# Lifts of the DeltaNet inverse shared by two engines, with key units, page sums and weight parts placed anew around them

## The chip, the cores and the metric

The kernel runs on the 8 cores of one Trainium2 chip, as one program per core. Each core takes one of the 8 blocks of 128 prompt tokens with all tokens before it, and one of the 8 sample rows; the cores don't talk to each other. The time is device microseconds of the slowest core. Engines are named as in the profile: PE is TensorE, DVE VectorE, ACT ScalarE, POOL GpSimd, SP SyncE (here the one that issues nearly all plain DMAs).

## The reference, cut to what matters

One decoder layer with two branches on the same input projection `proj = rms(x) @ w_in`, 12 blocks of 512 columns and a small one:

```
aq, ak, av, az, bq, bk, bv, bz, bb, ba, ga, gb = split(proj)
# branch A: differential attention, rotary, per head p0 - lam * p1; the sample row over 32 pages
#           of cached keys and values plus its own key
# branch B: q, k, v = silu(short_conv(bq, bk, bv)); chunked gated DeltaNet
lmat = where(strict, (k*beta) @ k.T * decay, 0);  amat = lmat + eye
sol  = triangular_solve(amat, rhs)      # per chunk and head
scan over chunks: S -> S * gl + kg.T @ (u - w @ S)
out = x + (sigmoid(ga) * (o_a @ w_up_a) + sigmoid(gb) * (o_b @ w_up_b)) @ w_out
```

The kernel uses chunks of 128 tokens. Outputs are y, keys and values, convolution tails and the DeltaNet state, for prompt and sample. All is float32; products of the large projections are made as three float32r products of high and low parts.

## The kernel before, in words

**Weights.** `w_in` streams as units of 128 x 512 (block n, row group k of 8), in the order BK, AQ, BQ, BV, AV, AK, then the blocks of the own tokens only. SP loads them into a ring of six (`wraw`, `WRING` = 6, L394). For BK, BV, AV and AK a unit is split: `whi` by ACT (`weights_hi`, L643), `wlo = wraw - whi` by POOL (`weights_lo`, L383). `whi` and `wlo` hold one block. `RIDING` is 6: the first six units of a block sit in the ring while the block before is still multiplied.

**Sample units.** `sample_unit(n, k)` (L1446) multiplies the sample's column by a raw weight unit: four matmuls with one stationary column. Its end signals `raw_used`. `raw_used` lets ACT write `whi` of that unit (the unit of the block before has been multiplied by then, as the sample unit stands behind it in program order) and lets SP reload the ring slot.

**TensorE's order around the change.** Features 4 to 7 of block BV (`features`, `feature_unit`, L1453); with feature 7, a sample unit of AV rides behind each of its first six units. Then eight `value_tile`s of AV with the transposes of the convolved values between, `qgram` (L1686) in tile 5, and after two units of tile 6 `running_sums(OWN, 2)` (L1505), which waits for `qk_done`. In value tile 7, the last, sample units of AK ride behind the first six units. Then the lifts: for stage 0 to 3, `lift(stage, 0)`, `lift(stage, 1)`, two units of `key_tile(0)`. Then for each of 8 chunks the scan (`scan_r` at L1713, `scan_w`, `scan_s`), with the next key tile's units and, from chunk 3, the cached values' products (L1741) between.

**The inverse.** The 32 systems (8 chunks x 4 heads, 128 x 128) are inverted in two parts. VectorE inverts the 128 diagonal blocks of 32 x 32 at once, one column per step (`invert(j)`, L1159 and L1160, j from 0 to 30; `invert_start` loads the blocks into PSUM). The result X goes to DRAM and comes back in another order (`xd_dram`, then `Xc`, four DMAs), VectorE transposes it to `Yc` (L1207). The lifts then combine 32-blocks to 64 (stages 0 and 1: L1663 to L1668, two groups G of 16 systems, small 32 x 32 matmuls) and 64-blocks to 128 (stages 2 and 3: L1670, L1672, 64 x 64). After each stage ACT copies the PSUM results out (`lift` of ACT, L773 to L785) and signals `lift_evac`; the next stage of that group waits for it. ACT also copies the four diagonal blocks of `Yc` (L814, `yd_done`), which stage 3 waits for. `xf_done` says that VectorE has put the 32-blocks where stage 1 writes beside them (L1213 to L1215, both groups).

**Convolution.** For feature f, VectorE scales the projection (`evac(f)`, L943), ACT makes the fourth tap (`tap3`, L665), VectorE three more (`conv_taps`, L950), ACT the tanh (L672), VectorE the silu (`conv_silu`, L959).

**Pages.** The sample's scores over 16 gathers of cached keys: POOL gathers (L532) and multiplies by the query (`score(g)`, L553), VectorE sums (`scores(g)`, L1106). Pages 4 to 9 are summed ahead of inversion steps 8, 12, 16, 20, 24 and 28 (`SCORE_STEPS`), 10 and 11 after the inversion. From g = 9 the products share one buffer, so each waits for the sum before. Then VectorE makes QK (L1193) and L1196, which is where `qk_done` stands; pages 12 to 15 are multiplied and summed on VectorE alone. SP reloads X only once page 12 is summed, since that page lies in its place.

## Time and profile before

| | |
|---|---|
| median of 3 runs | 494.53 us (492.88 to 497.94) |
| profiled execution | 493.74 us |
| its span, slowest core (0) | 492.2 us |
| spans of the 8 cores | 482.0 to 492.2 us |
| PE busy | 446.6 us (91%) |
| DVE busy | 282.9 us (57%) |
| ACT busy | 162.5 us (33%) |
| POOL busy | 148.6 us (30%) |
| chain that ended last | PE 65%, DVE 17%, DMA 6%, issue 6% |

The profile is one execution on the slowest core. "Busy" is recorded time of instructions; a busy PE says nothing of its clock, which stands as PEclk, the share of 2.4 GHz that was granted. A wait is listed as engine, its line, what released it, total us, times and longest.

### The profile page before, as it was taken

What the parts mean: (1) busy time and instruction counts of PE and PEld (TensorE: products, weight loads), DVE (VectorE), ACT (ScalarE), POOL (GpSimd) and SP (SyncE); (2) the same over time, 40 slices, a digit from 0 to 9 for tenths busy, and PEclk for the clock granted to TensorE, in tenths of its full rate; (3) what the DMA queues carried; (4) which work ended last, traced back from release to release, by engine and by line L of the source; (5) the groups of instructions that cost most, each with busy time, mean ns of one, the idle gap of its engine ahead of it and who ended that gap; (6) DMA issues with size and microseconds to landing.
All of it is one profiled execution on the core that took longest, in us unless ns stands there. A gap on an engine that the chain in (4) does not pass through costs nothing.

```text
span 492.2 us, 9753 instructions; the slowest of 8 cores (482.0 to 492.2 us)
## 1 busy us (share of the span) xinstructions
PE 446.6 (91%) x3595; PEld 317.5 (65%) x3595; DVE 282.9 (57%) x542; ACT 162.5 (33%) x327; POOL 148.6 (30%) x110
## 2 busy tenths in 40 slices
PE   1999899979899977996989999999967999999997
PEld 1777674658788646884669888887635455554453
DVE  2793478606889988885620188555611676741210
ACT  3860263247532342431382313222202234422010
POOL 0000000376576398847521221443520110010000
PEclk9999999989999997997985699999988999999999
DMA  7872006681015143416731300344694999912001
GB/s 174 275 217 64 25 0 168 176 235 33 15 31 161 44 104 112 128 49 211 170 88 44 108 0 1 95 154 140 129 310 186 263 323 257 353 48 67 2 2 44
DMA packets 30703, 61.61 MB, mean 125 GB/s; under 512 B 11448, under 2 KB 11840, under 8 KB 30656
## 3 DMA queue, kind: packets, MB, share of 16 engines
q1 hardware_dynamic: 26048, 44.20, 31.3%
q0 software_dynamic: 4608, 16.78, 11.1%
q8 instruction: 30, 0.49, 0.4%
q14 instruction: 17, 0.14, 0.1%
HBM read 58.31 MB, written 2.67 MB: 124 GB/s over the span
## 4 chain that ended last, share of the span: by engine, by line
PE 65%; DVE 17%; DMA 6%; issue 6%; ACT 3%; POOL 2%; DVEq 1%; SPq 0%; ACTq 0%; POOLq 0%
PE ps L1453 24%; PE ps L1759 7%; PE ps L1446 5%; DVE big L950 4%; DMA pages<-in_cache_v,ridx 4%; PE ps L1943 3%; PE ps L1922 3%; DVE kwork L1160 2%; DVE ps L1159 2%; DVE sc L1106 2%; PE ps L1604 2%; PE ps L1476 2%; PE ps L1741 2%; PE ps L1589 2%; PE ps L1860 2%
## 5 line engine op out<-in xcount | busy, mean ns | idle before, releaser
L519 POOL TENSOR_TENSOR sm<-sm,half 128x8 f32<-128x8 f32 (+3 forms) x18 | 23.3, 1297 | 161.3 <-DVE sm L968 62.9
L1453 PE MATMUL ps<-whi,xhi 128*128 128x512 f32 x128 | 58.5, 457 | 3.7 <-POOL wlo L383 3.7
L1453 PE MATMUL ps<-xhi,whi 128*128 128x512 f32 x128 | 54.3, 424 | 6.1 <-DVE wlo L383 6.1
L1453 PE MATMUL ps<-wlo,xhi 128*128 128x512 f32 x128 | 53.5, 418 | 0.0
L1453 PE MATMUL ps<-whi,xlo 128*128 128x512 f32 x128 | 53.3, 416 | 0.0
L1453 PE MATMUL ps<-xlo,whi 128*128 128x512 f32 x128 | 51.5, 402 | 0.0
L1453 PE MATMUL ps<-xhi,wlo 128*128 128x512 f32 x128 | 51.4, 402 | 0.0
L383 POOL TENSOR_TENSOR wlo<-wraw,whi 128x512 fp32r<-128x512 f32 x24 | 35.9, 1524 | 25.3 <-ACT whi L643 25.2
L950 DVE SCALAR_TENSOR_TENSOR big<-vmem,cst,big 128x1024 f32<-128x1024 f32 x24 | 38.0, 1583 | 2.8 <-ACT utail L666 0.6
L1453 PEld LDWEIGHTS ps<-whi,xhi 128*128 128x128 f32 x128 | 26.0, 203 | 14.7 <-issue 10.4
L1453 PEld LDWEIGHTS ps<-xhi,whi 128*128 128x128 f32 x128 | 25.0, 195 | 13.7 <-issue 9.3
L532 POOL DMA_INDIRECT pages<-in_cache_v,ridx x16 | 16.5, 1029 | 51.7 <-PE ps L1741 33.8
L1759 PE MATMUL ps<-wmem,xmem 128*128 128x512 f32 x64 | 30.8, 623 | 0.0
L1453 PEld LDWEIGHTS ps<-wlo,xhi 128*128 128x128 f32 x128 | 26.0, 203 | 6.3
L1453 PEld LDWEIGHTS ps<-whi,xlo 128*128 128x128 f32 x128 | 26.4, 206 | 4.1
L1453 PEld LDWEIGHTS ps<-xlo,whi 128*128 128x128 f32 x128 | 24.9, 194 | 5.7
L1446 PE MATMUL ps<-wraw,xcol 128*1 128x128 f32 x512 | 23.0, 271 | 6.0 <-DMA wraw<-in_w_chunks 5.2
L1453 PEld LDWEIGHTS ps<-xhi,wlo 128*128 128x128 f32 x128 | 25.0, 195 | 4.4
L1446 PEld LDWEIGHTS ps<-wraw,xcol 128*1 128x1 f32 x512 | 8.5, 81 | 25.9 <-issue 24.6
L967 DVE TENSOR_REDUCE sm<-kwork 128x8 f32<-128x512 f32 x9 | 6.1, 682 | 29.0 <-ACT kwork L837 28.9
L553 POOL TENSOR_TENSOR prod<-pages,qB 128x1024 f32<-128x1024 f32 x8 | 20.5, 2558 | 6.2 <-DVE sc L1106 6.1
L1759 PEld LDWEIGHTS ps<-wmem,xmem 128*128 128x128 f32 x64 | 12.0, 198 | 14.3 <-issue 14.3
(372 smaller groups left out, 865.7 us busy)
## 6 DMA issues: line engine op xcount, KB each, us to landing
wraw<-in_w_chunks SPq DMA_DIRECT2D x48, 256.0 KB, 3.8
wmem<-in_w_chunks SPq DMA_DIRECT2D x16, 512.0 KB, 11.2
big<-in_xT SPq DMA_DIRECT2D x8, 512.0 KB, 9.8
wraw<-in_w_chunks SPq DMA_DIRECT2D x8, 512.0 KB, 7.6
big<-in_w_out SPq DMA_DIRECT2D x8, 512.0 KB, 8.2
big<-in_w_up_b SPq DMA_DIRECT2D x4, 512.0 KB, 11.3
xmem<-in_w_up_a SPq DMA_DIRECT2D x4, 512.0 KB, 11.9
ld_dram<-big SPq DMA_DIRECT2D x32, 16.0 KB
```

The source lines that it names most:

```text
L383: ops.tensor_tensor(wlo[:, k, :], raw(n, k), whi[:, k, :].bitcast(F32), ALU.subtract).then_inc(s[lo_signal(n)[0]], 1)
L519: return nc.gpsimd.tensor_tensor(dst, src, n, ALU.pow).then_inc(signalled(signal), 1)
L532: nc.gpsimd.indirect_dma_start(page_buffer(g) if name == "cache_k" else pages[:, slot, :], None, a[name], bass.IndirectOffsetOnAxis(ap=rid ...
L553: nc.gpsimd.tensor_tensor(products(g).rearrange("p (a n) -> p a n", a=TPR), pages[:, g % PAGE_RING, :].rearrange("p (a n) -> p a n", a=TPR ...
L950: ins = V.scalar_tensor_tensor(yv, ub[:, f % 2, tap:tap + SEQ], convw[:, AH + f, tap:tap + 1], yv, ALU.mult, ALU.add)
L1106: V.tensor_reduce(sc[:, TPR * g:TPR * g + TPR, :].rearrange("p a e -> p (a e)"), products(g).rearrange("p (e d) -> p e d", d=DH), AX_X, AL ...
L1159: link(V.tensor_tensor(o3, bc(BP[:, j, j + 1:32], m), XB3[:, j, 0:m].unsqueeze(1).to_broadcast([P, n, m]), ALU.mult))
L1446: ins = T.matmul(ps[32 * g:32 * g + 1, 7, 0:HD], xcol[:, k:k + 1], raw(n, k)[:, g * HD:(g + 1) * HD], start=(k == 0), stop=(k == KD - 1), ...
L1453: ins = T.matmul(dst, left[u], right[v], start=first and i == 0, stop=last and i == 2, **more)
L1759: ins = T.matmul(bank(n % 2), xown[:, k, :], raw(n, k), start=(k == 0), stop=(k == KD - 1))
L1922: ins = T.matmul(bank((2, 0)[m] + i), src[:, k, :], w[:, k, i, :], start=(k == 0), stop=(k == AH - 1))
L1943: ins = T.matmul(bank(i), yT[:, k * P:(k + 1) * P], wout[:, k, i * W:(i + 1) * W], start=(k == 0), stop=(k == KD - 1))
```

## The change

- ACT takes the lifts of group 0 out of PSUM, VectorE those of group 1, each with its own signal (`lift_act`, `lift_dve`); TensorE waits per group. The diagonal copies are split, two on ACT (after stage 2) and two on VectorE, which now signals `yd_done`. `xf_done` comes after group 0's part; group 1's follows VectorE's first lift.
- One unit of key tile 0 follows each of the eight lifts.
- Sample units no longer ride singly: two stand behind unit 3 of feature 7 or of value tile 7, four after it.
- `whi` has its own signal, `whi_free`, so that ACT makes a high part when the weights have landed and the slot's last product is done; AV's six riding parts stand together behind `tanh(6)`. SP waits for `raw_used` besides the low part.
- `SCORE_STEPS` has a seventh entry and steps of three.
- VectorE runs `evac(6)` ahead of `invert_start`, and `conv_taps(6)` ahead of page sum 2 and of the first inversion steps.
- POOL's second value gather waits for `yd_done` and ACT's fourth lift.

```diff
-SCORE_STEPS = (8, 12, 16, 20, 24, 28)
+SCORE_STEPS = (8, 11, 14, 17, 20, 24, 28)
...
+    def whi_freed(n, k):
+        return s["whi_free"], (n - AV) * OWN + k + 1
...
# SP, weights(j0, j1)
-                    if n < BV:
+                    if n != BV:
                         sp.wait_ge(s["raw_used"], j - WRING + 1)
...
# SP, own_pairs
+                    sp.wait_ge(s["raw_used"], AK * KD + KD - WRING + 2 * i + 2)
                     weights_split(sp, AK, KD - WRING + 2 * i + 1)
...
# POOL
-        gather("cache_v", 1, "lift_mm", 8)
+        po.wait_ge(*once("yd_done"))
+        gather("cache_v", 1, "lift_act", 4)
...
# ACT, weights_hi
-                act.wait_ge(s["raw_used"], n * KD + k + 1)
+                if n == BV:
+                    act.wait_ge(s["raw_used"], n * KD + k + 1)
+                else:
+                    weights_landed(act, n, k)
+                    act.wait_ge(*(whi_freed(n, k) if k < OWN else (s["f_ready"], 2 * AH) if n == AV else (s["vt_ready"], NT)))
...
         tap3(6)
-        weights_hi(AV, 0, 3)
         tanh(6)
-        weights_hi(AV, 3, RIDING)
+        weights_hi(AV, 0, RIDING)
         tap3(7)
...
-        for G in range(2):
-            lift(0, G)
-        for b in range(4):
+        lift(0)
+        weights_hi(AK, RIDING, RIDING + 1)
+        lift(1)
+        weights_hi(AK, RIDING + 1, KD)
+        lift(2)
+        for b in range(2):
             r = slice(32 * b, 32 * b + 32)
-            ins = nc.scalar.activation(LTe[r, :, r], Yc[r], ACT.Copy)
-        ins.then_inc(once("yd_done")[0], 1)
-        weights_hi(AK, RIDING, RIDING + 1)
-        for G in range(2):
-            lift(1, G)
-        weights_hi(AK, RIDING + 1, KD)
-        for stage in range(2, 4):
-            for G in range(2):
-                lift(stage, G)
+            nc.scalar.activation(LTe[r, :, r], Yc[r], ACT.Copy)
+        lift(3)
...
# VectorE
+        evac(6)
         invert_start()
         conv_silu(5)
-        evac(6)
+        conv_taps(6)
         scores(2)
-        invert(0)
-        conv_taps(6)
-        invert(1)
+        conv_silu(6)
         scores(3)
-        conv_silu(6)
-        invert(2)
+        for j in range(4):
+            invert(j)
         evac(7)
-        invert(3)
         invert(4)
...
+        keep_inverse(0).then_inc(once("xf_done")[0], 1)
+        lift(0)
+        keep_inverse(1)
+        lift(1)
+        for b in range(2, 4):
+            r = slice(32 * b, 32 * b + 32)
+            ins = V.tensor_copy(LTe[r, :, r], Yc[r])
+        ins.then_inc(once("yd_done")[0], 1)
+        lift(2)
+        lift(3)
...
-        dve.wait_ge(s["lift_evac"], 8)
+        dve.wait_ge(s["lift_act"], 4)
+        dve.wait_ge(s["lift_dve"], 4)
...
# TensorE, own (value and key tiles)
-                if last and k < RIDING and n + 1 < AZ:
-                    sample_unit(n + 1, k)
+                if last and n == AV:
+                    if k < OWN:
+                        ins.then_inc(s["whi_free"], 1)
+                    if k == 3:
+                        sample_units(AK, 0, 2)
...
# TensorE, feature_unit and features
+            elif f == 2 * AH - 1:
+                ins.then_inc(s["whi_free"], 1)
...
-                if f == 2 * AH - 1 and k < RIDING:
-                    sample_unit(AV, k)
+                if f == 2 * AH - 1 and k == 3:
+                    sample_units(AV, 0, 2)
...
         features(7)
+        sample_units(AV, 2, RIDING)
...
-                pe.wait_ge(s["lift_evac"], 2 * stage + G - 1)
+                pe.wait_ge(s[("lift_act", "lift_dve")[G]], stage)
...
         value_tile(7, 0, KD)
+        sample_units(AK, 2, RIDING)
...
-        for stage in range(4):
-            for G in range(2):
-                lift(stage, G)
-            key_tile(0, 2 * stage, 2 * stage + 2)
+        for i in range(KD):
+            lift(i // 2, i % 2)
+            key_tile(0, i, i + 1)
```

VectorE's new `lift(stage)` makes the same copies for group 1 as ACT's does for group 0: two of 32 x 512 in stage 0, three in stage 1, two of 64 x 512 in stages 2 and 3, with `tensor_copy`, or `tensor_scalar` by -1 where the sign turns. `keep_inverse(G)` is the old preparation of `Xf[G]` as a function.

## Rows read from the trace of the kernel before

**Rows 1.** Cores view: span and granted clock, core 0 and core 6

```profile
core 0: 492.2 us, clock 0.950
...
core 6: 488.6 us, clock 0.979
```

**Rows 2.** Waits of TensorE and SyncE, core 0: total us, times, longest

```profile
PE ps L1505 <- DVE sm L1196: 4.9, 1, 4.9
...
SPq L437 <- DMA xd_dram<-kwork: 5.4, 1, 5.4
```

**Rows 3.** Stretches, core 0: PE, PEld, DVE, ACT, POOL busy, clock, DMA, GB/s

```profile
189.00:195.00 6.00, 6.00 (x20) 4.70 (x19) 4.88 (x10) 1.75 (x2) 5.21 (x3) 0.56 0.31 75
230.60:239.00 8.40, 8.36 (x38) 6.73 (x38) 8.09 (x7) 1.28 (x2) 3.08 (x2) 0.72 0.84 179
246.60:248.80 2.20, 2.20 (x130) 2.12 (x129) 1.82 (x5) 1.53 (x3) 1.27 (x1) 1.00 0.85 190
250.90:252.30 1.40, 1.22 (x98) 1.14 (x98) 0.00 (x0) 1.39 (x2) 0.00 (x0) 1.00 0.29 114
257.30:264.30 7.00, 7.00 (x65) 6.88 (x65) 0.00 (x0) 3.28 (x6) 1.26 (x1) 0.50 0.25 74
264.30:267.20 2.90, 2.90 (x8) 1.86 (x8) 0.00 (x0) 1.08 (x2) 0.00 (x0) 0.50 0.02 8
```

**Rows 4.** By line: L1713 (cores 0, 6), L1670 (core 1); ns, starts

```profile
L1713 PE MATMUL ps<-qB,big x64: 271/275/347, 280.2 to 352.6; 128*128 128x128 f32 x64
...
L1713 PE MATMUL ps<-qB,big x64: 271/275/309, 275.4 to 348.6; 128*128 128x128 f32 x64
...
L1670 PE MATMUL ps<-prod,big x32: 218/218/311, 259.1 to 261.0; 64*64 64x64 f32 x32
```

**Rows 5.** Timeline of VectorE, core 0: conv_taps(6), scores(9), scores(11), Yc transpose

```profile
171.23 5.74 DVE L950 SCALAR_TENSOR_TENSOR big<-vmem,cst,big 128x1024 f32<-128x1024 f32 x3 [0.17 <-DVE kwork L1160]
...
219.34 1.22 DVE L1106 TENSOR_REDUCE sc<-prod 128x16 f32<-128x1024 f32 x1 [0.17 <-DVE kwork L1160]
...
228.24 1.22 DVE L1106 TENSOR_REDUCE sc<-prod 128x16 f32<-128x1024 f32 x1 [2.90 <-POOL prod L553]
...
244.35 1.25 DVE L1207 STREAM_TRANSPOSE pages<-kwork 128x1024 f32<-128x1024 f32 x1 [3.43 <-DMA kwork<-xd_dram]
```

**Rows 6.** Timeline of ScalarE, core 0: tanh(6), stage 0, diagonal copies

```profile
177.12 1.06 ACT L672 ACTIVATE vmem<-big 128x1024 f32<-128x1024 f32 x1 [4.70 <-DVE big L950]
...
247.95 0.59 ACT L773 ACTIVATE kwork<-ps 32x512 f32<-32x512 f32 x1 [0.45 <-PE ps L1664]
...
250.37 4.25 ACT L814 ACTIVATE big<-pages 32x1024 f32<-32x1024 f32 x4
```

**Rows 7.** Timeline of GpSimd, core 0: AV low parts, product 10, AK low parts

```profile
171.52 6.59 POOL L383 TENSOR_TENSOR wlo<-wraw,whi 128x512 fp32r<-128x512 f32 x3 [7.58 <-ACT whi L643]
178.84 4.75 POOL L383 TENSOR_TENSOR wlo<-wraw,whi 128x512 fp32r<-128x512 f32 x3 [0.73 <-ACT whi L643]
...
221.60 2.41 POOL L553 TENSOR_TENSOR prod<-pages,qB 128x1024 f32<-128x1024 f32 x1
...
239.92 7.95 POOL L383 TENSOR_TENSOR wlo<-wraw,whi 128x512 fp32r<-128x512 f32 x6 [2.51 <-ACT whi L643]
```

**Rows 8.** Chain that ended last, core 0: start us, us, what

```profile
230.64 2.04 PE ps L1505 x8
...
239.02 0.89 PE ps L1453 x3
...
240.25 0.89 PE ps L1453 x3
...
281.68 2.08 PE ps L1453 x9
```

**Rows 9.** Timeline of SyncE's queue, core 0: the reload of X

```profile
233.10 4.52 SPq L394 DMA_DIRECT2D kwork<-xd_dram  x4
```

**Rows 10.** Timeline of TensorE, core 0: five sample units together

```profile
96.51 1.46 PE L1446 MATMUL ps<-wraw,xcol 128*1 128x128 f32 x40 [0.74 <-ACT srow L637]
```

More of the change, by code:

```diff
@@ L109, in _program @@
         act_once=(
-            "xcs_ready bba_evac g_exp g_ln lam_exp aq_evac exal qB_ready qT_ready q_tap3 qth_ready q2sq egO_ready yd_done pr_ready wn_ready "
+            "xcs_ready bba_evac g_exp g_ln lam_exp aq_evac exal qB_ready qT_ready q_tap3 qth_ready q2sq egO_ready pr_ready wn_ready "
             "o_gdn sth_ready szr_ready sT_ready soT_ready sgt_ready ysT_ready").split(),
@@ L114, in _program @@
             "sq_done qrot_done uq_evac qconv_done q2_done bn_used x_inv qk_done qlmean_ready "
-            "yc_done qg_done xf_done skmean_ready sk_done mx1_ready diag8_ready scx_ready prs_ready xown_ready son_ready "
+            "yc_done qg_done xf_done yd_done skmean_ready sk_done mx1_ready diag8_ready scx_ready prs_ready xown_ready son_ready "
             "gomean_ready sconv_done sa_used srs_ready sy_done ob_done um_done kS_used sos_ready szr_used o_mean snew oa_done "
@@ L326, in _program, with lifted @@
     LIFT_BANK = (4, 2)
+    def lifted(G, b, rows, n):
+        return ps[rows, LIFT_BANK[G] + b, :].rearrange("p (e n) -> p e n", n=n)
     def qrows(f):
@@ L762, in scale_values, with lift @@
             ins.then_inc(s["vs_done"], 1)
[L764 to L770 removed]
+        def lift(stage):
+            act.wait_ge(s["lift_mm"], 2 * stage + 1)
             if stage == 0:
[L773 to L774 removed]
+                nc.scalar.activation(t1s[0][32:64], lifted(0, 0, slice(32, 64), 32), ACT.Copy)
+                ins = nc.scalar.activation(t1s[0][96:P], lifted(0, 1, slice(96, P), 32), ACT.Copy)
             elif stage == 1:
                 act.wait_ge(*once("xf_done"))
[L777 to L779 removed]
+                nc.scalar.activation(Xf[0][32:64, :, 0:32], lifted(0, 0, slice(32, 64), 32), ACT.Copy, scale=-1.0)
+                nc.scalar.activation(LTe[0:32, 0:16, 32:64], lifted(0, 0, slice(0, 32), 32), ACT.Copy, scale=-1.0)
+                ins = nc.scalar.activation(LTe[64:96, 0:16, 96:P], lifted(0, 1, slice(64, 96), 32), ACT.Copy, scale=-1.0)
             elif stage == 2:
                 for i in range(2):
[L782 removed]
+                    ins = nc.scalar.activation(Xf[0][64:P, 8 * i:8 * i + 8], lifted(0, i, slice(64, P), 64), ACT.Copy)
             else:
                 for i in range(2):
[L785 to L786 removed]
+                    ins = nc.scalar.activation(LTe[0:64, 8 * i:8 * i + 8, 64:P], lifted(0, i, slice(0, 64), 64), ACT.Copy, scale=-1.0)
+            ins.then_inc(s["lift_act"], 1)
         act.wait_ge(s["cy_done"], 8)
@@ L1187, in _ @@
             invert(j)
-        for g in range(SCORED + len(SCORE_STEPS), LATE):
-            scores(g)
+        scores(LATE - 1)
         dve.wait_ge(*once("qgram_ready"))
@@ L1209, in _, with keep_inverse @@
         V.tensor_tensor(q2T[:], q2T[:], rv, ALU.mult).then_inc(once("qg_done")[0], 1)
-        dve.wait_ge(*once("qg_done"))
-        for G in range(2):
+        def keep_inverse(G):
             e = slice(16 * G, 16 * G + 16)
@@ L1214, in _, with lift @@
             V.tensor_copy(Xf[G][0:32, :, 0:32], Xc[0:32, e])
-            ins = V.tensor_copy(Xf[G][32:64, :, 32:64], Xc[32:64, e])
-        ins.then_inc(once("xf_done")[0], 1)
+            return V.tensor_copy(Xf[G][32:64, :, 32:64], Xc[32:64, e])
+        def lift(stage):
+            e = slice(16, 32)
+            dve.wait_ge(s["lift_mm"], 2 * stage + 2)
+            if stage == 0:
+                V.tensor_copy(t1s[1][32:64], lifted(1, 0, slice(32, 64), 32))
+                ins = V.tensor_copy(t1s[1][96:P], lifted(1, 1, slice(96, P), 32))
+            elif stage == 1:
+                V.tensor_scalar(Xf[1][32:64, :, 0:32], lifted(1, 0, slice(32, 64), 32), -1.0, None, ALU.mult)
+                V.tensor_scalar(LTe[0:32, e, 32:64], lifted(1, 0, slice(0, 32), 32), -1.0, None, ALU.mult)
+                ins = V.tensor_scalar(LTe[64:96, e, 96:P], lifted(1, 1, slice(64, 96), 32), -1.0, None, ALU.mult)
+            elif stage == 2:
+                for i in range(2):
+                    ins = V.tensor_copy(Xf[1][64:P, 8 * i:8 * i + 8], lifted(1, i, slice(64, P), 64))
+            else:
+                for i in range(2):
+                    ins = V.tensor_scalar(LTe[0:64, 16 + 8 * i:24 + 8 * i, 64:P], lifted(1, i, slice(0, 64), 64), -1.0, None, ALU.mult)
+            ins.then_inc(s["lift_dve"], 1)
+        dve.wait_ge(*once("qg_done"))
+        keep_inverse(0).then_inc(once("xf_done")[0], 1)
[8 more added lines that the diff above has]
+        lift(3)
         def own_key():
@@ L1434, in _, with sample_units @@
         T = nc.tensor
+        def sample_units(n, k0, k1):
+            for k in range(k0, k1):
+                sample_unit(n, k)
         def sample_unit(n, k):
@@ L1709, in scan_r @@
         def scan_r(c):
-            pe.wait_ge(s["lift_evac"], 8)
+            pe.wait_ge(s["lift_act"], 4)
+            pe.wait_ge(s["lift_dve"], 4)
             pe.wait_ge(s["s_done"], c + 1)
@@ L1771, in beside @@
                 own_units(AZ, k0, k1)
-        for stage in range(4):
-            for G in range(2):
-                lift(stage, G)
-            key_tile(0, 2 * stage, 2 * stage + 2)
+        for i in range(KD):
+            lift(i // 2, i % 2)
+            key_tile(0, i, i + 1)
         for t in range(NT):
```

13 lines of the change are left out of this document (removed).

## The prediction

> **What bounds the kernel now.** I read the cores view first [rows 1]. The profiled execution took 493.74 us, 1.54 us more than the span of core 0, its slowest; my sum is made against that, and it stands 0.8 us below the median of the runs (494.53). Then waits: the one to see is TensorE's 4.9 us for qk_done [rows 2]. Last the table by stretch [rows 3]: TensorE is recorded busy all through the lifts, but in stages 2 and 3 (257.3 on) core 0 has granted clock 0.50, that is 1.2 GHz, and after the waits of the value start and of qk_done it has 0.56 and 0.72. So TensorE sets the pace except at these places. The first scan step starts at 280.2 us on core 0 and at 275.4 on core 6 [rows 4]; what follows is 492.2 - 280.2 = 212.0 and 488.6 - 275.4 = 213.2 us, which the change doesn't touch. Hence I forecast where L1713 starts and add the tail.
>
> **Value start.** The change lets ScalarE make the high parts of block AV once a whi slot is free, but in program order all six now stand behind tanh(6), which needs conv_taps(6). VectorE ran conv_taps(6) at 171.2 to 177.0 [rows 5] and tanh(6) followed at 177.1 [rows 6]. scores(2) and invert(0) go behind conv_taps(6), about 1.8 us, so it runs 169.4 to 175.2 and tanh(6) ends at 176.4. GpSimd's eight low parts, the first three of which stood ahead of tanh(6) at 171.5 [rows 7], thus begin at 177.0. Three took 6.59 us beside conv_taps, three 4.75 beside mixed work, six 7.95 with little beside them [rows 7]. I take five at 1.6 and three at 2.1 to 2.2 us behind conv_taps(7): the last ends at 177.0 + 13.9 = 190.9. Before, two more followed the three that ended at 183.6, about 4.5 us with their wait: 188.1. So the block's last unit is 2.8 us later, though TensorE reaches the block sooner, its single-column work being taken out of feature 7; both only wait there. The clock falls as before and comes back within 189 to 195 [rows 3], where less slow work is left. I charge the value tiles 1.4 us of lateness; bounds 0 (GpSimd at its 1.3 us each) and 4.6 (all eight at 2.2 us: 194.6).
>
> The rows say that three low parts cost 6.59 us beside conv_taps, against 3 x 1.32 alone. The Trainium skill (SBUF — State Buffer, Who interferes with whom) says that a VectorE instruction with two SBUF inputs and a GpSimd one that reads SBUF exclude each other for a whole instruction. The trace agrees that they slow each other; by the page's rule each low part could wait for a whole tap (5.74 us for three), and three of them would end the chain some 3 us after my 190.9. I stay with the rows.
>
> **Page sums.** They move from every fourth inversion step to every third, so scores(10) fits into the loop. Before, scores(9) ran at 219.3, and GpSimd's products 10 and 11 each waited for the sum before, so scores(11) came at 228.2 [rows 5]. Now one sum more stands ahead of step 28 (1.22 us, and 0.3 us of GpSimd's later start), so scores(10) runs there at 220.9, product 11 starts at 222.2 and takes 2.4 us [rows 7], and scores(11) starts at 224.65: 3.6 us sooner. TensorE's running sums, behind qk_done, move from 230.6 [rows 8] to 227.1. TensorE gets there at 230.6 - 4.9 + 1.4 = 227.1, so nothing of the wait is left. The inversion ends 1.6 us later, at 224.0; its store took 5.4 us to land [rows 2], which is when page 12 is summed too, and both gate the reload: it moves from 233.1 [rows 9] to 229.5.
>
> **From there to the lifts.** Before: 246.6 [rows 3] - 230.6 = 16.0 us. At clock 0.72 for 8.4 us, 0.28 x 8.4 = 2.4 us of it is low clock, which goes. A lone sample unit costs 1.23 us (239.02 to 240.25) less three products at 2.08/9 us [rows 8], 0.54 us; in a group, five took 1.46 us [rows 10]. Grouping six saves 1.0 us. TensorE: 227.1 + 12.5 = 239.6. But the first lift also needs Yc: reload issued at 229.5, transpose 11.25 us later as before (233.1 to 244.35 [rows 5, 9]), 1.25 us long: 242.0. So the lifts start at 242.0, 4.6 us sooner, with 2.4 us of idle TensorE ahead of them on core 0, where before TensorE itself came last.
>
> **Lifts.** At full clock stage 0 takes 2.2 us for both groups and one group of stage 1 1.2 us [rows 3]; one group of stages 2 and 3 1.9 us (core 1, 259.1 to 261.0 [rows 4]). With eight key units at 0.75 and two sample units at 0.55: 2.2 + 2.4 + 7.6 + 6.0 + 1.1 = 19.3 us, then three units of key tile 1, 2.1 us: the scan starts at 242.0 + 21.4 = 263.4. What hides the evacuations: each group has the other group's lift and two key units before its next stage, over 2.5 us. ScalarE's longest is stage 1, 3 x 0.59 us [rows 6]. VectorE's copy of a lift from PSUM isn't shown; I bound it by half and twice ScalarE's 0.59 and take 0.65, near it, since both read the same 32 or 64 partitions by 512. At 1.2 us three make 3.6 and would show up to 1 us per stage, 4 in all. The diagonal copies, ScalarE's 4.25 us for four [rows 6], are halved between the engines, ahead of stage 3 on both; were that cover gone they'd cost 2.1 us. GpSimd's gather of value page 1 waits for yd_done and ScalarE's fourth lift instead of stage 3; it comes sooner, and its reader only at scan step 3. SP's added waits for raw_used are met before the low parts they stand beside; behind them are AK 6 and 7, landed by about 242. The high parts of AK are freed by value tile 7 itself, from 234 on, and GpSimd ends the six by 243, ahead of the key units.
>
> Core 0 thus saves 280.2 - 263.4 = 16.8 us, of which some 8 is low clock. On core 6 the same steps meet at about 242 too: scan at 263.4 to 264.5, end at 476.6 to 477.7. With 1.5 us around the span and 2 us for a brief fall of the clock on one core of eight: **481 us**.
>
> **Rivals.**
> - Clock lost in the lifts, 494 us. Core 0 sat at 0.50 through all 64x64 lifts and the key units between, 7.0 us a stage against 2 x 1.9 [rows 3, 4]. The 2.4 us of idle are new and stand just ahead of the small lifts, with few key units behind. If the clock falls there: 8.7 us for stages 0 and 1 (at most twice 4.6), 14.0 for stages 2 and 3, eight key units at 1.43 (2.9 us for two) 11.4, samples 1.3, key tile 1 3.8: 39 us less a little at the end, scan at 280. Core 0 ends where it did, core 6 at 280 + 213.2, with 1.5 around it 494.7. For it: my own idle. Against: a reload that lands sooner, or value tiles later than I charge, closes the gap. Chance 0.33.
> - Slower than before, 497 us: the clock is still low when the first scan steps come, since only three units of key tile 1 stand ahead of them. Place: scan step 0 on a core with core 6's long tail. Price: 2 to 5 us more, scan at 282 to 285. It decides once the scan starts after 279 on core 6 (279 + 213.2 + 1.5 is the time before). Chance 0.11.
> - The page sums don't get their 3.6 us, 485 us: GpSimd starts the pages later and is late at every third step (product, gather and gaps against three steps and a sum, both a little over 4 us by my count). Then qk_done stays near 230.6 and only the lifts and the grouped samples gain: 481 + 3.6. Chance 0.09.
>
> **Chances and range.** The forecast has 0.47; its own range is 476 to 487. Over 1% (about what a measurement of this kernel can tell from no change) is below 489.6 or above 499.5. Faster: 0.47 + 0.09 less a little, 0.55. Within 1%: 0.33 and half of the slower case, 0.38. Slower: 0.07. The range goes from the forecast's low end over both clock cases: 476 to 497.
>
> **What would show it.** L1664 first near 242 and L1713 near 263 to 265; lift stretches at clock 1.00 with L1670 at 218 ns; no wait for qk_done; scores(11) near 224.7; GpSimd's low parts of AV ending near 191. L1670 at 311 ns on the slowest core and L1713 near 280 with L1664 at 242 mean the clock case. The sum is wrong altogether if VectorE's lift copies take over 1.5 us, or the value tiles come more than 5 us late.

## The result, and the profile after

The changed kernel takes **502.61 us** (median of 5 runs, 499.17 to 520.69) beside 494.75 us for the kernel before (5 runs, 492.88 to 497.94): ratio 1.0127, 95% interval 1.0075 to 1.0179. It is slower by some 6 us, where 481 us was forecast. Ratios here and below leave out executions in which the cores of a die ran disturbed at a lower clock, medians only where they are called undisturbed, and where too few of those remained for an interval, their times are named.

The cores view of the changed kernel's profiled execution (500.33 us), against [rows 1]:

```profile
core 0: 497.5 us, clock 0.936
core 1: 498.8 us, clock 0.936
...
core 7: 495.8 us, clock 0.932
```

Seven of the eight cores have a mean clock below 0.950, the lowest of before (core 0); core 2 is at 0.954. Core 6 was at 0.979 and no core is near it now. Where it is lost shows in the stretches of core 1, the slowest (columns as in [rows 3]):

```profile
242.20:246.60 4.40, 3.73 (x147) 2.90 (x136) 2.28 (x3) 2.41 (x4) 3.81 (x4) 1.00 0.47 124
246.60:250.70 4.10, 3.01 (x126) 2.11 (x126) 2.70 (x5) 1.11 (x2) 0.89 (x1) 1.00 0.45 133
250.80:255.80 5.00, 5.00 (x109) 3.50 (x108) 0.93 (x2) 1.19 (x2) 1.27 (x1) 0.50 0.26 74
255.80:266.00 10.20, 10.20 (x71) 8.63 (x70) 3.30 (x6) 3.19 (x4) 0.00 (x0) 0.50 0.05 18
266.00:278.00 12.00, 12.00 (x75) 9.94 (x74) 1.78 (x3) 2.31 (x5) 2.00 (x2) 0.50 0.19 47
...
390.00:395.00 5.00, 5.00 (x42) 2.17 (x40) 2.83 (x5) 2.30 (x4) 1.27 (x1) 1.00 0.91 276
395.50:410.50 15.00, 14.69 (x111) 8.25 (x100) 10.22 (x15) 5.61 (x12) 1.27 (x1) 0.81 0.99 283
```

The lifts start on this core at 242.9 us, 5.6 us sooner than the 248.5 of before, and run at 1.00 until 250.8. From there to 278 the granted clock is 0.50 (1.2 GHz), though TensorE is recorded busy without a gap. All eight cores show it: the low stretch in the lifts lasts 27.3 to 37.5 us, where before six cores had 6.8 us and cores 0 and 2 had 23.9. Core 1 of before, in the same columns, at 0.50 and then back at 1.00 behind a pair of key units:

```profile
260.90:267.70 6.80, 6.80 (x45) 5.64 (x44) 0.00 (x0) 2.69 (x5) 1.26 (x1) 0.50 0.26 77
267.80:274.90 7.10, 7.10 (x79) 6.46 (x78) 0.33 (x1) 3.67 (x7) 2.00 (x2) 1.00 0.29 56
```

Later, from 395.5 on, there is a second loss: 15 us at 0.81, a level that the profile of before shows nowhere.

By line, core 0, against [rows 4] (durations in ns, first and last start; L1712 is stage 2 of the lifts, L1757 the first product of a scan step):

```profile
L1757 PE MATMUL ps<-qB,big x64: 270/275/348, 279.7 to 352.1; 128*128 128x128 f32 x64
...
L1712 PE MATMUL ps<-prod,big x32: 311/311/366, 255.6 to 259.0; 64*64 64x64 f32 x32
```

Stage 2 takes 311 ns a product instead of 218, and the scan starts at 279.7. Before it was 280.2 on this core, so here the 5.9 us by which the lifts start sooner are lost in them; core 6, whose scan started at 275.4, now starts it at 280.0.

Ahead of the lifts nearly all went as forecast or better. Timelines of VectorE, ScalarE, GpSimd, SyncE's queue and TensorE, core 0, which answer to [rows 5 to 9]:

```profile
168.39 4.06 DVE L954 SCALAR_TENSOR_TENSOR big<-vmem,cst,big 128x1024 f32<-128x1024 f32 x3
...
223.10 1.22 DVE L1110 TENSOR_REDUCE sc<-prod 128x16 f32<-128x1024 f32 x1 [0.89 <-POOL prod L562]
...
235.69 1.19 DVE L1208 STREAM_TRANSPOSE pages<-kwork 128x1024 f32<-128x1024 f32 x1
...
244.59 0.68 DVE L1223 COPY kwork<-ps 32x512 f32<-32x512 f32 x1 [3.51 <-PE ps L1706]
```

```profile
172.60 1.06 ACT L686 ACTIVATE vmem<-big 128x1024 f32<-128x1024 f32 x1 [6.69 <-DVE big L954]
...
242.05 0.59 ACT L781 ACTIVATE kwork<-ps 32x512 f32<-32x512 f32 x1 [1.44 <-PE ps L1706]
...
260.52 2.12 ACT L825 ACTIVATE big<-pages 32x1024 f32<-32x1024 f32 x2
```

```profile
174.32 12.43 POOL L391 TENSOR_TENSOR wlo<-wraw,whi 128x512 fp32r<-128x512 f32 x8 [11.42 <-ACT whi L657]
```

```profile
227.96 3.49 SPq L402 DMA_DIRECT2D kwork<-xd_dram  x4
```

```profile
225.50 2.05 PE L1544 MATMUL ps<-cst,gb 128*128 128x128 f32 x8 [2.81 <-DVE sm L1197]
```

Low parts (GpSimd's) end at 186.8, the running sums start at 225.5, the transpose for the lifts runs at 235.7. VectorE takes half of a stage 0 lift out in 0.68 us.

Last, TensorE's waits (total us, times, longest), first core 0 within 235 to 281 us, then two lines of core 1 over the whole span:

```profile
PE ps L1482 <- issue: 3.0, 1, 3.0
PE ps L1706 <- issue: 0.3, 1, 0.3
```

```profile
PE ps L1785 <- DMA pages<-in_cache_v,ridx: 7.9, 2, 4.2
...
PE ps L1544 <- DVE sm L1197: 2.8, 1, 2.8
```

The "issue" of 3.0 us, for which the profile names no wait, comes on core 0 just as the clock falls (248.6 to 279.3 us at 0.50). Other cores show such a stop or a wait for the transpose (L1705 <- L1208) shortly before or as the clock falls. The experiments take these apart.

### The profile page after: what moved, and what is told of

The parts are those of the page before. It is cut to its first block, busy times and chain, and to the rows that moved or that the text cites. A ratio compares the mean times of both kernels' runs of the same rounds, so it can differ in the third digit from the quotient of the medians.

```text
span 498.8 us, 9791 instructions; the slowest of 8 cores (488.2 to 498.8 us)
## 1 busy us (share of the span) xinstructions
PE 450.4 (90%) x3595; PEld 321.1 (64%) x3595; DVE 290.0 (58%) x553; ACT 156.0 (31%) x316; POOL 146.5 (29%) x110
## 4 chain that ended last, share of the span: by engine, by line
PE 66%; DVE 14%; DMA 8%; issue 6%; ACT 3%; POOL 2%; DVEq 0%; SPq 0%; ACTq 0%; POOLq 0%
PE ps L1489 24%; PE ps L1803 7%; DMA pages<-in_cache_v,ridx 5%; PE ps L1482 4%; DVE big L954 4%; PE ps L1986 3%; PE ps L1965 3%; PE ps L1870 2%; PE ps L1515 2%; DMA big<-in_xT 2%; PE ps L1645 2%; PE ps L1903 2%; PE ps L1785 2%; PE ps L1630 2%; DMA wraw<-in_w_chunks 2%
## 5 line engine op out<-in xcount | busy, mean ns | idle before, releaser
L391 POOL TENSOR_TENSOR wlo<-wraw,whi 128x512 fp32r<-128x512 f32 x24 | 33.2, 1413 | 22.0 <-ACT whi L657 22.0
L954 DVE SCALAR_TENSOR_TENSOR big<-vmem,cst,big 128x1024 f32<-128x1024 f32 x24 | 36.8, 1535 | 3.3 <-ACT utail L680 1.4
L1489 PEld LDWEIGHTS ps<-xhi,whi 128*128 128x128 f32 x128 | 24.9, 194 | 14.7 <-issue 10.2
L1803 PE MATMUL ps<-wmem,xmem 128*128 128x512 f32 x64 | 33.0, 659 | 0.0
L1281 DVE SCALAR_TENSOR_TENSOR qB<-qB,exal,ps 128x128 f32<-128x128 f32 x32 | 9.0, 343 | 22.0 <-PE ps L1848 18.2
L562 POOL TENSOR_TENSOR prod<-pages,qB 128x1024 f32<-128x1024 f32 x8 | 20.5, 2566 | 2.4 <-DVE sc L1110 2.2
```

Source lines behind the costliest of these rows:

```text
L391: ops.tensor_tensor(wlo[:, k, :], raw(n, k), whi[:, k, :].bitcast(F32), ALU.subtract).then_inc(s[lo_signal(n)[0]], 1)
L562: nc.gpsimd.tensor_tensor(products(g).rearrange("p (a n) -> p a n", a=TPR), pages[:, g % PAGE_RING, :].rearrange("p (a n) -> p a n", a=TPR ...
L954: ins = V.scalar_tensor_tensor(yv, ub[:, f % 2, tap:tap + SEQ], convw[:, AH + f, tap:tap + 1], yv, ALU.mult, ALU.add)
L1489: ins = T.matmul(dst, left[u], right[v], start=first and i == 0, stop=last and i == 2, **more)
L1803: ins = T.matmul(bank(n % 2), xown[:, k, :], raw(n, k), start=(k == 0), stop=(k == KD - 1))
```

## The experiments

**One unit or two behind the lifts.** The first run restores TensorE's old order in the changed kernel, the second puts the new order alone into the kernel before.

```diff
-        for i in range(KD):
-            lift(i // 2, i % 2)
-            key_tile(0, i, i + 1)
+        for stage in range(4):
+            for G in range(2):
+                lift(stage, G)
+            key_tile(0, 2 * stage, 2 * stage + 2)
```

> The changed kernel, but TensorE's order in the lifts is the old one: both lifts of a stage, then two key units together (two lines change). Theory 1 (the clock): after a fall the granted clock comes back in a stretch of dense products, and one key unit behind each lift leaves no such stretch; so here most cores come back to full clock behind stage 0 or 1, show about 7 us at 0.50 instead of 27 to 37, start the first scan step near 268 instead of 280 (low parts and lifts start 4 to 6 us sooner than in the kernel before, and those cores lost 6.8 us there), and the time is 482 to 490, 0.96 to 0.985 of before. Cores that stay low as cores 0 and 2 did before start it at 275. Theory 2 (the lower clock comes from the evacuation by two engines or from the earlier start, not from TensorE's order): 0.50 for 27 us or more on all cores as before this edit, first scan step near 280, 498 to 503.

> The kernel before, with one edit: one key unit behind each lift instead of two behind each pair. ScalarE still takes every lift out. Theory 1 (the clock): all eight cores stay at 0.50 from the fall to the first key tile, some 25 to 35 us instead of 6.8 us on six of them; the first scan step, now at 270.6 to 280.2, comes at 280 to 287 on all, and the time is 1.01 to 1.02 of before, 499 to 506. Theory 2 (the order of key units does nothing to the clock): the waits for ScalarE between the lifts are covered better, the first scan step stays or comes up to 3 us sooner, and the time is within 1% of before.

The first had two undisturbed executions, 489.96 and 496.5 us, too few for an interval. Its profile (496.5) has both cases: six cores at 0.50 for 3.4 to 17.1 us, scan at 264.3 to 272.2; cores 3 and 5 for 37.5 us, scan at 281. So pairs of units let the clock come back on most cores, not on all. The second took 502.05 us, 1.0132 of before (1.0059 to 1.0205): as much as the whole change. All its cores are low for 20.5 to 27.3 us in the lifts, and scans start at 281.6 to 286.6. Core 0, by stretch:

```profile
251.60:259.20 7.60, 5.82 (x240) 4.43 (x240) 2.18 (x4) 6.04 (x8) 1.64 (x2) 1.00 0.56 140
261.30:282.30 21.00, 21.00 (x176) 17.60 (x169) 0.00 (x0) 7.18 (x13) 2.45 (x2) 0.50 0.10 26
```

The order of the key units alone is enough for a loss of this size. Theory 1 holds for the second run, and for the first in six cores of eight.

**Key units in front.** Two units behind each lift of stages 0 and 1, none behind the others.

```diff
         for i in range(KD):
             lift(i // 2, i % 2)
-            key_tile(0, i, i + 1)
+            if i < 4:
+                key_tile(0, 2 * i, 2 * i + 2)
```

> The changed kernel, with the eight key units put two behind each of the first four lifts (stages 0 and 1) and none behind the other four. Theory 1 (the clock): the dense work lies where the lifts of 32-row blocks begin, so the clock either doesn't fall or comes back within some 7 us; the lifts and key units then take near the 21.4 us that their instructions take at full clock, plus up to 3 us of waits for the evacuation between the last lifts, the first scan step starts at 263 to 269, and the time is 478 to 488. Theory 2 (small products keep the clock low whatever stands between them): 0.50 for over 20 us, first scan step near 278 to 282, 498 to 503.

488.04 us, 0.9852 of before (0.9788 to 0.9916). Core 0:

```profile
244.00:248.60 4.60, 4.60 (x78) 3.72 (x78) 2.35 (x5) 0.00 (x0) 0.43 (x1) 0.50 0.27 98
248.70:255.00 6.30, 5.73 (x206) 4.21 (x204) 2.14 (x4) 2.40 (x4) 1.28 (x1) 1.00 0.01 3
255.30:261.20 5.90, 5.90 (x103) 5.81 (x103) 2.56 (x4) 3.39 (x5) 0.00 (x0) 1.00 0.31 92
```

The clock still falls, but comes back with the dense units of stage 0: 3.4 to 13.7 us low instead of 27.3 to 37.5, scans at 265.0 to 271.1. With no other edit than where eight units stand, 14 us are gained.

**Does that order help by itself, and what is the split of the evacuation worth?** The same order in the kernel before; and in the changed kernel with ScalarE taking out all eight lifts.

> The kernel before with one edit: the eight key units two behind each of the first four lifts. Nothing else of the change is in it. Theory 1 (the clock in the lifts is what TensorE's order sets, whatever the rest of the change does): 0.50 for at most 14 us on every core instead of up to 24; the lifts, 5 us later than in the changed kernel (244 to 249), plus 25 us give a first scan step at 270 to 274 and 486 to 490 us, 0.983 to 0.992 of before. Theory 2 (the order helps only where VectorE takes half of the lifts out): waits for ScalarE between the lifts of stages 2 and 3, with no key unit to cover them, cost 3 to 6 us, the first scan step comes at 274 to 280 and the time is within 1% of before.

> The changed kernel with the key units in front (as in the run of 488.0 us, 0.985 of before), but ScalarE takes all eight lifts out again, and VectorE only keeps the inverse and writes two of the four diagonal copies. Theory 1 (the split pays where no key unit stands behind a lift): ScalarE takes about 0.6 us an instruction, some 1.2 us a lift, and the stretch from the first lift to the first scan step grows by 2 to 5 us, 490 to 493. Theory 2 (TensorE is the bound of the lifts at any clock): within 1.5 us of 488.

502.44 us, 1.0165 of before (1.0104 to 1.0226), and 501.08 us, 1.0149 (1.0068 to 1.023). Both theories of both runs were too mild. Waits of TensorE, in the lifts: core 0 of the first, then core 1 of the second.

```profile
PE ps L1453 <- POOL wlo L383: 4.9, 2, 3.2
```

```profile
PE ps L1468 <- POOL wlo L391: 3.3, 1, 3.3
PE ps L1685 <- issue: 1.7, 1, 1.7
```

The last high parts stand behind ScalarE's evacuations of both groups (in the kernel before, behind its four diagonal copies as well), so they come late, GpSimd's low parts do too, and TensorE waits for them on all eight cores, 4.6 to 5.2 us in the first kernel, 3.3 us in the second. The clock falls there and stays at 0.50 for 20.5 to 23.9 us, and nothing but lifts follows up to the next key tile. The split of the evacuation, for which I had expected 2 to 5 us, is worth 13 us in this order (501.08 against 488.04), by keeping that wait away.

**The page sums.** Back at every fourth step, in the changed kernel and in the one with the units in front.

```diff
-SCORE_STEPS = (8, 11, 14, 17, 20, 24, 28)
+SCORE_STEPS = (8, 12, 16, 20, 24, 28)
```

> The changed kernel with the page score sums back at every fourth inversion step (six in the steps, two behind). Theory 1: the running sums wait 3 to 4 us longer for VectorE (they ended at 225.5 to 227.6), the lifts start 2 to 4 us later, and with the clock at 0.50 through them in both kernels the first scan step comes 2 to 4 us later: 1.004 to 1.008 of the changed kernel, 504 to 507. Theory 2: the first scan step is set by something that this doesn't move (the time at which the clock comes back), and the time is that of the changed kernel within 1 us.

> The changed kernel with the key units in front, but the page score sums back at every fourth inversion step. Theory 1 (with the clock kept, the sooner sums are worth what they move): running sums and lifts 3.5 to 4.5 us later, since with the sums at every third step they ended at 226 to 230, and the time 491 to 493, 3 to 5 us more than 488. Theory 2 (idle time of TensorE ahead of the running sums and how the clock stands there matter more): the lifts start later but the slowest core ends within 1.5 us of 488.

502.51 us (1.016 of before, 1.0095 to 1.0224) and 488.51 us (0.9877, 0.98 to 0.9954): no difference from 502.61 and 488.04. The sums do gain what was forecast (running sums at 228.5 to 234.7 in these two, 225.5 to 230.5 in the other two), but it isn't kept. In the second kernel the longer wait brings a low stretch ahead of the lifts, and then no core is at 0.50 in them; core 0:

```profile
231.00:237.70 6.70, 4.74 (x15) 4.19 (x16) 6.50 (x10) 0.60 (x1) 2.90 (x2) 0.50 0.51 136
247.60:268.30 20.70, 19.58 (x491) 16.01 (x488) 10.01 (x15) 9.03 (x15) 5.08 (x4) 1.00 0.26 81
```

In the first, scans start 2 to 6 us later, core by core (281.7 to 286.8), yet its slowest core needs 212.9 us after that instead of 219.2. Theory 2 holds for both, in the first by another way than it says.

**VectorE's and ScalarE's old order at the value start,** with the units in front.

> The kernel with the key units in front, with VectorE's old order in the first inversion steps (evacuation, sums and subtractions between steps 0 to 3) and ScalarE's three high parts ahead of the last tanh but one. It undoes the earlier start of the value products and part of the earlier page sums. Theory 1 (this order is worth what it moves): the low parts of the value weights end 1 to 3 us later than 186 to 191, running sums and lifts start 1 to 3 us later, 489 to 492. Theory 2 (a later start of the lifts is given back, as with the page sums, by a low stretch of the clock that falls ahead of the lifts instead of in them): within 1.5 us of 488.

488.78 us, 0.9871 (0.9799 to 0.9944), within a microsecond of 488.04: nothing that these runs can tell. The low parts here end at 184.6 to 193.9 against 187.5 to 190.8.

**One unit ahead of the first lift,** where TensorE waits for the transpose; then the same with both last high parts made early.

```diff
+        key_tile(0, 0, 1)
         for i in range(KD):
             lift(i // 2, i % 2)
             if i < 4:
-                key_tile(0, 2 * i, 2 * i + 2)
+                key_tile(0, 2 * i + 1, min(2 * i + 3, KD))
```

```diff
         lift(0)
-        weights_hi(AK, RIDING, RIDING + 1)
+        weights_hi(AK, RIDING, KD)
         lift(1)
-        weights_hi(AK, RIDING + 1, KD)
```

> The changed kernel with one key unit ahead of the first lift, where TensorE stood idle for 1.1 to 1.9 us waiting for the transpose, then two behind each of the next three lifts and one behind the fourth. Theory 1 (idle time ahead of the lifts brings the clock down, and dense work early holds it): the idle time is filled, fewer cores fall, none for more than 7 us, the first scan step comes 1 to 2 us sooner, 484 to 487. Theory 2 (what brings it down is the 32-row products of the lifts themselves): the same number of cores fall for the same 3 to 14 us, the unit only moves ahead, 487 to 489.

> The run with one key unit ahead of the first lift (494.0 us) plus one edit: ScalarE writes the high parts of both last key chunks behind the first lift's evacuation, not one behind the first and one behind the second. In that run TensorE stood 1.42 to 1.45 us on all eight cores before the eighth key unit, waiting for its low part, and the granted clock fell to 0.50 within 2.2 us of it on every core and stayed there for 13.7 to 20.5 us. Theory 1 (that wait brought the clock down): the wait shrinks to under 0.6 us, the lifts of stages 2 and 3 run at full clock on most cores, the first scan step starts at 263 to 268 instead of 269.7 to 275.9, and the time is 482 to 487. Theory 2 (the clock falls because no dense work is left behind the third and fourth lift, whatever TensorE waits for): it falls at 255 to 261 as before this edit, 492 to 495.

The first gave 0.9967 (0.992 to 1.0014), with an undisturbed median of 492.28 us (five of ten executions; the median of all is 494.03): 4 to 6 us worse than without its edit, by the times and by the ratios. TensorE reaches the eighth unit sooner, and its low part isn't there. Core 1, the wait and the stretches around it:

```profile
PE ps L1489 <- POOL wlo L391: 1.4, 1, 1.4
```

```profile
252.80:255.20 2.40, 2.16 (x25) 1.78 (x26) 2.34 (x4) 0.00 (x0) 0.10 (x1) 1.00 0.53 138
255.30:269.00 13.70, 13.70 (x115) 13.06 (x114) 3.44 (x6) 5.78 (x9) 2.08 (x3) 0.50 0.22 64
```

The second edit takes just this wait away: 485.31 us, 0.982 (0.9709 to 0.9931). Six cores are still at 0.50 sooner in the lifts, for 3.4 to 10.2 us, but none falls between the eighth unit and the scan. Core 1 again:

```profile
253.50:269.30 15.80, 15.80 (x344) 13.71 (x344) 9.26 (x15) 7.54 (x12) 2.00 (x2) 1.00 0.16 48
```

So a wait of 1.4 us cost 7 us (492.28 against 485.31, undisturbed), by the clock.

**The stops that the profile calls issue.** In the changed kernel they come ahead of the same two of TensorE's instructions, on every core at the one or the other (0.8 to 3.1 us). The profile's DMA view has the instruction queue (its packets, of 16 KB, come 4 to 6 us apart on core 0 in the lifts), and weight loads of 512 KB are in flight beside it. The edit, in the changed kernel and in the one with the units in front:

```diff
-        own_pairs(0, RAW_PAIRS)
-
         sp.wait_ge(s["lift_mm"], 8)
+        own_pairs(0, RAW_PAIRS)
```

> The changed kernel with one edit: SyncE sends the three 512 KB loads of the last products' weights only behind the eighth lift, not from 237 us on. TensorE stands 1.0 to 3.1 us in the lifts of the changed kernel with no wait that the profile shows, always before the same two of its instructions, each time about 1.4 us behind a 16 KB packet of the instruction queue. Theory 1 (weights in flight delay that packet): with the loads gone the stops shrink to under 0.5 us, the clock holds or falls later, and the time is 485 to 495. Theory 2 (TensorE uses up its instructions faster than the queue brings them in the lifts, traffic or not): the stops stay at 1 to 3 us, the clock is at 0.50 for 27 us or more on most cores, 500 to 505.

> The same held loads in the kernel with the key units in front (488.0 us). Theory 1 (weights in flight delay the instruction packets): the stops of 0.9 to 2.0 us that three of its cores show among the lifts vanish, the low clock in the lifts falls from 3.4 to 13.7 us to 0 to 7 us, 484 to 487. Theory 2 (traffic has no part in it): within 1.5 us of 488. If the held loads come late for the last products, it is slower than 489 with a wait before them.

497.79 us, 1.0061 (1.002 to 1.0102), and 487.32 us, 0.9845 (0.975 to 0.994). The profile of the first decides more than its time. The stops shrink to at most 0.9 us on every core; what is left is the wait for the transpose, 1.5 to 3.2 us on five of the eight and 0.7 us on core 6. Waits of core 1, then of core 5, and the stretch from 256 to 262 us, core 1, then core 5:

```profile
PE ps L1482 <- issue: 0.6, 1, 0.6
PE ps L1706 <- issue: 0.5, 1, 0.5
...
PE ps L1705 <- DVE pages L1208: 2.7, 1, 2.7
```

```profile
256.00:262.00 6.00, 6.00 (x78) 5.05 (x76) 1.30 (x2) 2.79 (x5) 0.22 (x1) 1.00 0.00 0
...
256.00:262.00 6.00, 6.00 (x57) 5.04 (x51) 3.42 (x5) 0.36 (x1) 0.41 (x1) 0.50 0.01 3
```

Cores 0, 1 and 6, without a wait of that length, never fall in the lifts; their scans start at 264.5 to 267.7 and they end at 475.9 to 480.2. Cores 2, 3, 4, 5 and 7 fall within 2.2 us of the wait's end, stay at 0.50 for 34.1 to 37.5 us and end at 491.1 to 496.0. Same code, same order: so the changed order does no harm where nothing brings the clock down, and costs some 15 us on a core where something does. That held loads shorten the stops is shown; that the reason is their traffic beside the instruction queue is the likely reading, no run tries it otherwise. In the kernel with the units in front the stops vanish too; three cores, behind waits of 1.5 to 2.2 us for the transpose, still fall, for 3.4 to 6.8 us. Its median is within 1.5 us of 488.04, so the time doesn't tell its two theories apart.

**Both causes gone.** The changed order with two units ahead of the lifts (one behind each of the first six lifts, none behind the last two) and the loads held:

> The changed kernel with its own order, one key unit behind a lift, but with two key units drawn ahead of the first lift (so that the last two lifts have none behind them) and the three 512 KB loads held. Theory 1 (the order of one unit behind each lift is harmless as long as nothing brings the clock down, and it is the idle time ahead of the lifts and the stops among them that do): no core is at 0.50 in the lifts, the first scan step comes 22 to 24 us after the first lift, at 264 to 270, and the time is 480 to 486. Theory 2 (small products with one unit between them are too thin to hold the clock): 0.50 for over 20 us on most cores, 495 to 503.

495.95 us, 1.0018 (0.997 to 1.0065). In the lifts theory 1 holds on all eight cores of the profiled execution (498.68 us): no core at 0.50, scans at 260.8 to 265.5. The time that theory 1 gave, 480 to 486 us, did not come: in this execution another loss stands behind the lifts. The stretch from 380 to 480 us, core 1, then core 2:

```profile
380.00:480.00 100.00, 89.82 (x778) 48.85 (x776) 37.63 (x59) 21.11 (x49) 3.75 (x4) 0.99 0.38 108
...
380.00:480.00 100.00, 98.21 (x752) 51.56 (x751) 35.85 (x56) 19.79 (x45) 3.75 (x4) 0.81 0.34 98
```

Cores 2 to 5 stay at 0.81 for 118 to 122 us and end at 491.5 to 497.1, the others at 474.3 to 480.9. In six further undisturbed executions (491.65 to 496.57) one to three cores end above 485 at a mean clock of 0.94 to 0.96 and most others below 480. That fits single cores falling to 0.50 in the lifts, as with the loads held above, but was not profiled. Nor is it shown that the order brings the loss at 0.81: pairs of cores with a mean clock of 0.91 to 0.93 stand among the executions of the kernel before as well. So the stretch of the lifts is explained here, the time of this run is not.

With the units early, the last high parts early and the loads held, one unit ahead of the lifts or two; the two runs with more rounds repeat them:

```diff
+        key_tile(0, 0, 2)
         for i in range(KD):
             lift(i // 2, i % 2)
             if i < 4:
-                key_tile(0, 2 * i, 2 * i + 2)
+                key_tile(0, (2, 4, 6, 7)[i], (4, 6, 7, 8)[i])
```

> The run with one key unit ahead of the first lift and both last high parts early (485.3 us), plus the three 512 KB loads held until the eighth lift. Theory 1 (two separate causes bring the clock down in the lifts: the wait for the transpose ahead of the first lift, and stops for instructions among them): the stops of 0.8 to 1.9 us inside the lifts vanish, only a core whose transpose is over 1.5 us late still falls, most first scan steps come at 262 to 268, and the time is 480 to 484. Theory 2 (either alone is enough, and holding the loads adds nothing once a unit fills the wait): within 1.5 us of 485.

> Two key units ahead of the first lift, two behind each of the first two, one behind the third and fourth, both last high parts early, loads held. Theory 1 (two units, 3.3 us, cover the wait for the transpose on every core): no core falls in the lifts, the first scan steps come within 2 us of 21.5 plus the first lift's start, 479 to 483. Theory 2 (on cores whose transpose is in time the units delay the lifts, and fewer are left to cover the evacuations): lifts start up to 2 us later and TensorE waits over 1 us between later lifts, 484 to 488.

> The version with one key unit ahead of the first lift, both last high parts early and the loads held, timed in more rounds, as its undisturbed executions were too few for an interval (483.2 and 483.7 us). Theory 1: 0.974 to 0.982 of before, 481 to 486, faster than the kernel before by more than the two differ between executions. Theory 2 (with all cores at full clock through the lifts, a pair of cores falls to a granted clock of 0.81 in the attention stage in most executions): most executions over 490, no ratio below 0.99.

> The version with two key units ahead of the first lift, timed in more rounds beside the one with one unit. Theory 1 (the second unit covers the transposes that come over 1.5 us late): within 2 us of the other, below it if a core falls in the lifts there. Theory 2 (the second unit's riding sample products wait up to 2.8 us for a weight chunk, which itself brings the clock down): equal or slower by up to 2 us.

The first two had two undisturbed executions each: 483.21 and 483.67 us, 483.95 and 481.51 us. In more rounds one unit gave 483.66 us (482.78 undisturbed), **0.9777 of before (0.9718 to 0.9836)**, two gave 481.86 us, **0.9779 (0.9713 to 0.9844)**. They beat both kernels and don't differ from each other. With one unit, cores whose transpose is late still fall, for at most 10.2 us; with two, none falls in the profile of the last run (in the earlier one, one core did, beside a wait of 2.8 us for a weight chunk). Its core 7, from first lift to scan:

```profile
246.80:266.40 19.60, 19.60 (x484) 16.77 (x484) 10.99 (x19) 9.88 (x16) 4.52 (x4) 1.00 0.01 4
```

**The loads held in the kernel before, alone.**

> The kernel before, with only the three 512 KB loads held until the eighth lift. Theory 1 (its fall in the lifts, 6.8 us on six cores and 23.9 on two, follows stops of 1.2 to 2.2 us for instructions): the stops shrink to under 0.9 us, no core or at most two are at 0.50 in the lifts, the first scan step comes at 270 to 273 on all, and the time is 484 to 489. Theory 2 (ScalarE alone taking out the lifts gives TensorE waits enough to fall anyway): 0.50 as before, within 1% of before.

491.8 and 492.29 us undisturbed, too few for an interval. Neither theory holds as it stands. The stops of 1.4 us that cores 0 and 2 had before stage 1 are gone, and with them their 23.9 us at 0.50. But all eight cores now show the same other wait and 6.8 us at 0.50 behind it, core 0:

```profile
PE ps L1670 <- ACT big L779: 2.2, 1, 2.2
```

```profile
260.30:267.00 6.70, 6.70 (x44) 5.55 (x43) 0.00 (x0) 2.62 (x5) 1.26 (x1) 0.50 0.00 0
267.10:274.00 6.90, 6.90 (x78) 6.28 (x77) 0.09 (x1) 3.66 (x7) 2.00 (x2) 1.00 0.17 27
```

So the kernel before fell too, behind ScalarE's evacuation, but its pairs of units brought it back.

## Why the prediction was wrong, step by step

- **Value start.** Forecast low parts 177.0 to 190.9, measured 174.3 to 186.8. conv_taps(6) took 4.06 us, not 5.74, since GpSimd no longer runs beside it, so all that follows is sooner, and eight low parts took 12.4 us, not 13.9. The 1.4 us of lateness did not come: TensorE still waits 2.8 us for qk_done, which I had at nothing.
- **Page sums.** scores(11) at 223.1 against 224.65, running sums at 225.5 against 227.1. Right in kind, undersized.
- **To the lifts.** Start at 240.7 against 242.0 on core 0, 238.3 to 244.6 over the cores. I took the transpose 11.25 us behind the reload's issue, as on core 0 before; it came 7.7 us behind it (227.96 to 235.69), and over the cores that time is 8.7 to 11.4 us before and 7.7 to 11.2 after. So one core's value was no base for a wait of 2.4 us. The idle time ahead that I forecast at 2.4 us is absent on core 0 and 1.0 to 2.6 us on cores 3, 6 and 7.
- **Lifts: the step that failed.** "At full clock ... the scan starts at 242.0 + 21.4 = 263.4." Measured on core 0: 39.0 us, scan at 279.7. I wrote down the other sum as a rival (39 us, scan at 280) with the mechanism, the small lifts at 0.50 with few key units behind, and gave it 0.33 against 0.47. What I missed in the trace of before: cores 0 and 2 fell before the same lifts behind another stop than the other six (1.4 us of issue before stage 1, against 1.2 to 2.2 us of waiting for ScalarE before stage 2). Several stops can bring the clock down (for instructions, for ScalarE, for the transpose), so a forecast that names one gap of its own had counted one chance of several. And I didn't ask why six cores lost only 6.8 us: two units together had brought them back, as the run with the new order alone shows (20.5 to 27.3 us), and that is the very thing that the change takes away.
- **The size at full clock** was 2.3 to 2.9 us short: 23.7 to 24.3 us on the three cores with held loads that never fell, in the changed order, against 21.4. VectorE's copy took 0.68 us (0.65 taken).
- **The tail.** Taken at 212.0 to 213.2 us. It was 211.2 to 217.8 on seven cores and 219.2 on core 1, the slowest. On core 1 it was 211.4 us before. Now its 15 us at 0.81 are worth 15 x 0.19 = 2.8 us, its waits for value pages are 7.9 us against 5.2, and it has 13.6 us at 0.50 around the scores' start, not 6.8, worth 3.4 us: 8.9 us in all, somewhat more than the 7.8 us by which its tail grew. (Core 6, whose 213.2 us the rival took, had waited 9.3 us for value pages, so such waits alone don't set the tail.) From the rival's 494.7 us to the 500.3 of the profiled execution it is the tail, 219.2 for 213.2. It isn't the other rival's way: that one had the clock still low at the scan with the scan at 282 or later, where core 1 starts it at 279.5. Why this tail grew was not tried.
- **Page sums without their gain** didn't happen; that they gain and it isn't kept was no rival of mine.

A kernel with three more edits, the order of the key units, the early high parts and the held loads, which keep the clock, takes 481.9 us. That this is near the forecast time proves none of its steps.

## What to carry to other kernels

A gap of TensorE among small products must be priced by what the clock does after it, not by its length: here 1.4 us of waiting for a low part cost 7 us. Ask of every stretch of small products which dense work brings the clock back if it falls, and let that work stand in blocks early in the stretch rather than spread thinly; then take away the gaps, all of them from some 1 us on: one alone can be enough, whatever TensorE waits for. And a gain ahead of such a stretch can come to nothing at the end, as the page sums show.

## What the runs showed of the hardware

- Recorded busy is no cover: TensorE was busy all 6.0 us of 256 to 262 at 0.50 in one core and at 1.00 in another of the same execution, amid the same lifts and key units (the second further on in them). What differed was a wait of 2.7 us that had ended some 13 us before.
- In all twenty profiles, from 6 us ahead of the first lift to the first scan step, TensorE stopped 101 times for 1.39 us or more with the granted clock not already at 0.50, and each time the clock was at 0.50 within 2.4 us of the stop's end, whether the stop was a wait for the transpose, for a low part, for ScalarE, for a weight chunk or had no name. Of 33 stops of 1.00 to 1.38 us 20 were followed by a fall, of 60 between 0.45 and 0.99 us two. Of the 121 falls there, 120 have a stop of 1 us or more just ahead.
- TensorE stops for 0.8 to 3.1 us with no wait named, before the same two instructions, at most 0.9 us once 1.5 MB of weight loads are held back.
- The granted clock has a level of 0.81 besides 0.50 and 1.00. In the profiles it always came in pairs of cores (0 and 1, 2 and 3, 4 and 5, 6 and 7): for up to 15.1 us at a time in the changed kernel, for 118 to 122 us on cores 2 to 5 in the run in which no core fell in the lifts. The Trainium skill (TensorE: Matmul & The Clock Gate, Seeing it yourself) tells of a current limit that takes a whole die to 13/16 of the clock once three of its cores run dense products. The level agrees (13/16 is 0.8125). That the whole die goes does not agree in these profiles: cores 0 and 1 were at 0.99 to 1.00 beside 2 and 3 in the same 100 us, and 6 and 7 beside 4 and 5. An estimate by that rule: each of the eight cores would have lost 100 x 3/16 = 19 us there; four did. In an execution without a profile it may have been the whole die (535.95 us, in the first experiment: cores 4 to 7 with a mean clock of 0.81).
